# Four modulation chunks made ahead, twenty beside the norms of the two mixers

### Which function is being tuned?

```python
silu_c = jax.nn.silu(c)
silu_cc = jax.nn.silu(c_ctx)
for i in range(DEPTH):            # DEPTH = 2, D = 1024
    mod_l = jnp.split((silu_c @ ada_w[i] + ada_b[i])[:, None, :], 6, axis=-1)
    mod_c = jnp.split(silu_cc @ ada_w[i] + ada_b[i], 6, axis=-1)
    h_l = ada_modulate(x, norm_mix[i], mod_l[0], mod_l[1])       # 512 latent tokens
    h_c = ada_modulate(ctx_s, norm_mix[i], mod_c[0], mod_c[1])   # 256 context tokens
    ... # layer 0: RWKV-7 mixer, layer 1: gated linear attention (GLA)
    x = x + mod_l[2] * y_l
    x = x + mod_l[5] * peer(ada_modulate(x, norm_ffn[i], mod_l[3], mod_l[4]), ...)
    ... # the same for the context, except in the last layer
return rms_norm(x, final_norm)

def ada_modulate(x, g, shift, scale):
    return rms_norm(x, g) * (1 + scale) + shift
```

### What does the change do?

The stage `modulation` makes four chunks, 0 to 3, without a loop, in one stage with the preparation of the conditioning; each chunk's weights come in two halves, with a semaphore for each. The other 20 chunks are jobs of `norm_modulate`: 12 beside the norm of layer 0's mixer (4 behind each pair of tiles), 8 beside that of layer 1's (3, 3 and 2). A job has one of three weight buffers; SyncE loads the biases of all jobs ahead of the first tiles, and stores the rows behind the last load. On TensorE and VectorE the jobs stand between the pairs, in program order; ScalarE has no part in them.

```diff
--- before.py
+++ after.py
@@ -49,6 +49,10 @@
 RING = 10
 BIG_NEG = -3.0e38
 
+MOD_CHUNKS = DEPTH * 6 * D // ADA_BLOCK
+MOD_FIRST = 4
+MOD_BESIDE = (tuple(range(4, 16)), tuple(range(16, MOD_CHUNKS)))
+
 SEGMENTS = ((0, 0, CTX_TILES), (1, CTX_TILES, TILES))
 
 
@@ -159,11 +163,13 @@
-        k.update(ident=ident, eps=eps, masks=masks)
-        modulation(nc, t, mod)
+        cond_act = sb("cond_act", [P, KD, 2])
+        k.update(ident=ident, eps=eps, masks=masks, cond_act=cond_act)
+        modulation(nc, t, k, mod)
         if stop == "mod": return
         for layer in range(DEPTH):
-            norm_modulate(nc, t, k, layer, "norm_mix", 0, t["x_all"] if layer == 0 else xs, mod, h_tok, h_feat, need_tok=False)
+            norm_modulate(nc, t, k, layer, "norm_mix", 0, t["x_all"] if layer == 0 else xs, mod, h_tok, h_feat, need_tok=False,
+                          jobs=MOD_BESIDE[layer])
...
-def modulation(nc, t, mod):
-
-    NB, UN = ADA_BLOCK, 6
+def mod_views(t, mod):
+
+    return (t["ada_b"].rearrange("l (g n) -> (l g) n", n=ADA_BLOCK),
+            mod.rearrange("r l (g n) -> (l g) r n", n=ADA_BLOCK))
+
+
+def modulation(nc, t, k, mod):
+
+
+    NB, UN = ADA_BLOCK, MOD_FIRST
+    act = k["cond_act"]
+    bias, rows = mod_views(t, mod)
     with ExitStack() as held:
         def sb(name, shape, dt=F32):
             return held.enter_context(nc.sbuf_tensor(name, shape, dt))
         cond = sb("cond", [P, KD, 2])
         sig = sb("sig", [P, KD, 2])
-        act = sb("cond_act", [P, KD, 2])
         w = [sb(f"ada_w{i}", [P, KD, NB]) for i in range(UN)]
         b = [sb(f"ada_b{i}", [2, NB]) for i in range(UN)]
         o = [sb(f"mod_o{i}", [2, NB]) for i in range(UN)]
         ps = [held.enter_context(nc.psum_tensor(f"mod_ps{i}", [2, NB], F32)) for i in range(UN)]
-        with stage(nc, "loaded", "sig_done", "act_done") as (block, loaded, sig_done, act_done):
+        halves = (slice(0, KD // 2), slice(KD // 2, KD))
+        with stage(nc, *[f"w_loaded{i}{half}" for i in range(UN) for half in range(2)], "b_loaded", "loaded", "sig_done",
+                   "act_done", "multiplied", "added", "stored") as (block, *sems):
+            w_loaded, (b_loaded, loaded, sig_done, act_done, multiplied, added, stored) = sems[:2 * UN], sems[2 * UN:]
+
             @block.sync
             def _(sp):
                 sp.dma_start(cond[:, :, :], t["cond"]).then_inc(loaded, 16)
+                for i in range(UN):
+                    for half, ks in enumerate(halves):
+                        sp.dma_start(w[i][:, ks, :], t["ada_w"][i, :, ks, :]).then_inc(w_loaded[2 * i + half], 16)
+                for i in range(UN):
+                    sp.dma_start(b[i][:, :], bias[i:i + 1].broadcast_to([2, NB])).then_inc(b_loaded, 16)
+                for i in range(UN):
+                    sp.wait_ge(added, i + 1)
+                    sp.dma_start(rows[i], o[i][:, :]).then_inc(stored, 16)
+                sp.wait_ge(stored, 16 * UN)
 
             @block.scalar
...
@@ -227,85 +254,43 @@
             def _(dve):
                 dve.wait_ge(sig_done, 1)
                 dve.tensor_tensor(act[:, :, :], cond[:, :, :], sig[:, :, :], ALU.mult).then_inc(act_done, 1)
-                dve.wait_ge(act_done, 1)
...
-            def passes(eng, step):
-                step(eng, 0)
-                with eng.Fori(1, n_passes) as p:
-                    step(eng, p)
-
...
-            def load_step(sp, p):
+                dve.wait_ge(b_loaded, 16 * UN)
                 for i in range(UN):
-                    if not first(p):
-                        sp.wait_ge(added, (p - 1) * UN + i + 1)
-                    chunk = bass.ds(p * UN + i, 1)
-                    sp.dma_start(w[i][:, :, :], t["ada_w"][chunk].rearrange("o p k n -> p (o k) n")
-                                 ).then_inc(w_loaded[i], 16)
-                    sp.dma_start(b[i][:, :], bias[chunk].broadcast_to([2, NB])).then_inc(w_loaded[i], 16)
-
-            def tensor_step(pe, p):
+                    dve.wait_ge(multiplied, i + 1)
+                    dve.tensor_tensor(o[i][:, :], ps[i][:, :], b[i][:, :], ALU.add).then_inc(added, 1)
+
+            @block.tensor
+            def _(pe):
+                pe.wait_ge(act_done, 1)
                 for i in range(UN):
-                    pe.wait_ge(w_loaded[i], p * 32 + 32)
-                    if not first(p):
-                        pe.wait_ge(added, (p - 1) * UN + i + 1)
                     for c in range(KD):
+                        if c % (KD // 2) == 0:
+                            pe.wait_ge(w_loaded[2 * i + c // (KD // 2)], 16)
                         last = pe.matmul(ps[i][:, :], act[:, c, :], w[i][:, c, :], start=(c == 0), stop=(c == KD - 1))
                     last.then_inc(multiplied, 1)
...
-def norm_modulate(nc, t, k, layer, gain, which, xs, mod, h_tok, h_feat, need_tok, ahead=()):
...
+    ident, eps, act = k["ident"], k["eps"], k["cond_act"]
+    bias, rows = mod_views(t, mod)
+    JOB_BUFS = 3
...
+        job_w = [sb(f"{tag}jw{n}", [P, KD, ADA_BLOCK]) for n in range(JOB_BUFS if jobs else 0)]
+        job_b = [sb(f"{tag}jb{n}", [2, ADA_BLOCK]) for n in range(len(jobs))]
+        job_o = [sb(f"{tag}jo{n}", [2, ADA_BLOCK]) for n in range(len(jobs))]
+        job_ps = [held.enter_context(nc.psum_tensor(f"{tag}jps{n}", [2, ADA_BLOCK], F32)) for n in range(JOB_BUFS if jobs else 0)]
...
@@ -313,9 +298,60 @@
...
+            PAIRS_HERE = sum(hi - lo for _, lo, hi in segments) // 2
+            jobs_of = [[m for m in range(len(jobs)) if m * PAIRS_HERE // max(len(jobs), 1) == n] for n in range(PAIRS_HERE)]
+
+            def pairs_and_jobs(eng, step, job_step):
+
+                if not jobs:
+                    over_pairs(eng, step, segments)
+                    return
+                n = 0
+                for seg, lo, hi in segments:
+                    for ii in range(lo // 2, hi // 2):
+                        step(eng, ii, n, seg)
+                        for m in jobs_of[n]:
+                            job_step(eng, m)
+                        n += 1
+
+            def job_tensor(pe, m):
+                buf = m % JOB_BUFS
+                pe.wait_ge(jw_loaded[buf], 16 * (m // JOB_BUFS + 1))
+                if m >= JOB_BUFS:
+                    pe.wait_ge(j_added, m - JOB_BUFS + 1)
+                for c in range(KD):
+                    last = pe.matmul(job_ps[buf][:, :], act[:, c, :], job_w[buf][:, c, :], start=(c == 0), stop=(c == KD - 1))
+                last.then_inc(j_multiplied, 1)
+
+            def job_vector(dve, m):
+                if m == 0:
+                    dve.wait_ge(jb_loaded, 16 * len(jobs))
+                dve.wait_ge(j_multiplied, m + 1)
+                dve.tensor_tensor(job_o[m][:, :], job_ps[m % JOB_BUFS][:, :], job_b[m][:, :], ALU.add).then_inc(j_added, 1)
+
+            def loads(sp):
+
+                if not jobs:
+                    over_pairs(sp, load_step, segments)
+                    return
+                ends = [min(JOB_BUFS + len(jobs) * n // PAIRS_HERE, len(jobs)) for n in range(PAIRS_HERE - 1)] + [len(jobs)]
+                n, m = 0, 0
+                for seg, lo, hi in segments:
+                    for ii in range(lo // 2, hi // 2):
+                        load_step(sp, ii, n, seg)
+                        while m < ends[n]:
+                            if m >= JOB_BUFS:
+                                sp.wait_ge(j_multiplied, m - JOB_BUFS + 1)
+                            sp.dma_start(job_w[m % JOB_BUFS][:, :, :], t["ada_w"][jobs[m]]).then_inc(jw_loaded[m % JOB_BUFS], 16)
+                            m += 1
+                        n += 1
...
@@ -338,7 +374,14 @@
-                over_pairs(sp, load_step, segments)
+                for m, chunk in enumerate(jobs):
+                    sp.dma_start(job_b[m][:, :], bias[chunk:chunk + 1].broadcast_to([2, ADA_BLOCK])).then_inc(jb_loaded, 16)
+                loads(sp)
+                for m, chunk in enumerate(jobs):
+                    sp.wait_ge(j_added, m + 1)
+                    sp.dma_start(rows[chunk], job_o[m][:, :]).then_inc(j_stored, 16)
+                if jobs:
+                    sp.wait_ge(j_stored, 16 * len(jobs))
...
@@ -402,7 +445,7 @@
...
-                over_pairs(sc, lambda sc, *at: in_turn(scalar_part, sc, *at), segments)
+                pairs_and_jobs(sc, lambda sc, *at: in_turn(scalar_part, sc, *at), lambda sc, m: None)
...
             @block.vector
             def _(dve):
...
                 dve.wait_ge(factored, len(segments))
-                over_pairs(dve, lambda dve, *at: in_turn(vector_part, dve, *at), segments)
+                pairs_and_jobs(dve, lambda dve, *at: in_turn(vector_part, dve, *at), job_vector)
 
             @block.tensor
             def _(pe):
-                over_pairs(pe, lambda pe, *at: in_turn(tensor_part, pe, *at), segments)
+                pairs_and_jobs(pe, lambda pe, *at: in_turn(tensor_part, pe, *at), job_tensor)
 
```

(32 more changed lines are left out.)

### Where does the old version spend its time?

One profiled execution on the slowest core, in us unless ns is written; L12 is line 12 of the kernel. 1 busy time (PEld: TensorE's weight loads), 2 busy tenths in 40 slices (PEclk: granted clock), 3 DMA queues, 4 the chain that ended last, 5 costly groups with the idle time before them and its releaser, 6 DMA issues. The chain is left out here.

```text
span 6067.3 us, 90383 instructions
## 1 busy us (share of the span) xinstructions
PE 4727.6 (78%) x32848; PEld 2665.0 (44%) x32848; DVE 3254.0 (54%) x6982; ACT 1367.2 (23%) x4068; POOL 1478.9 (24%) x1404
## 2 busy tenths in 40 slices
PE   8698888896746878787877877597863887878776
PEld 1244788786433334343433433254632434434332
DVE  0333555553546757576675754473335665757544
ACT  0102333331012222222222222212401222222222
POOL 0000000000003434344443444200000443434443
PEclk9799999998868999899998999898786999999898
DMA  8444222225657999899999999733125999999998
GB/s 337 150 114 138 68 77 66 66 81 156 206 213 302 411 383 414 365 417 419 380 418 371 420 399 420 283 112 88 59 104 205 376 410 385 412 386 408 406 420 345
DMA packets 548602, 1696.99 MB, mean 280 GB/s; under 512 B 69282, under 2 KB 345042, under 8 KB 378708
## 3 DMA queue, kind: packets, MB, share of 16 engines
q0 software_dynamic: 184320, 1342.26, 53.9%
q1 hardware_dynamic: 309204, 312.50, 15.8%
q10 hardware_dynamic: 54656, 36.81, 1.9%
HBM read 1587.52 MB, written 103.96 MB: 279 GB/s over the span
## 5 line engine op out<-in xcount | busy, mean ns | idle before, releaser
L2157 PE MATMUL pe_sum<-pe_ring,pe_spread 128*128 128x512 f32 x5120 | 2464.6, 638 | 737.1 <-ACT pe_spread L2207 737.0
L2344 DVE CUSTOM_DVE_ANT_0 pe_junk<-pe_ring,pe_h 128x1024 f32<-128x1024 f32 x1280 | 1569.5, 1226 | 1166.0 <-DMA pe_ring<-in_experts,pe_ix 1133.5
L2157 PEld LDWEIGHTS pe_sum<-pe_ring,pe_spread 128*128 128x128 f32 x5120 | 1015.2, 204 | 2139.2 <-issue 1184.6
L2101 POOL DMA_INDIRECT pe_ring<-in_experts,pe_ix x1180 | 1323.8, 1122 | 1895.1 <-PE pe_sum L2157 1682.6
L2199 ACT ACTIVATE pe_ge<-pe_dots 128x4 f32<-128x4 f32 x320 | 65.7, 205 | 2282.0 <-DVE pe_dots L2344 2282.0
L2101 POOL DMA_INDIRECT pe_ring<-in_experts,pe_chosen x100 | 99.7, 997 | 1303.5 <-DVE pe_chosen L2305 1183.8
L2207 ACT ACTIVATE pe_spread<-ident,pe_w 128x128 f32<-128x128 f32 x1280 | 410.0, 391 | 30.0 <-ACT pe_w L2202 1.2
L2136 PE MATMUL pe_pq<-pe_hT,pe_wq 128*128 128x128 f32 x2560 | 299.5, 279 | 49.4 <-DMA pe_hT<-scratch_h_feat 49.4
L2136 PEld LDWEIGHTS pe_pq<-pe_hT,pe_wq 128*128 128x128 f32 x2560 | 298.4, 196 | 65.9 <-DMA pe_hT<-scratch_h_feat 38.8
L2202 ACT ACTIVATE pe_w<-pe_ga,pe_ge 128x1 f32<-128x1 f32 x1280 | 273.0, 284 | 10.7 <-ACT pe_ge L2199 0.4
L898 POOL COPY rk_value<-rk_raw 128x256 f32<-128x256 f32 x24 | 9.6, 400 | 1042.0 <-POOLq L62 601.2
(11 more groups left out here) (297 smaller groups left out, 4998.0 us busy)
## 6 DMA issues: line engine op xcount, KB each, us to landing
ada_w<-in_ada_w SPq DMA_DIRECT2D x24, 2048.0 KB
rk_raw<-scratch_parts SPq DMA_DIRECT2D x48, 512.0 KB, 4.9
scratch_parts<-pj_o SPq DMA_DIRECT2D x42, 512.0 KB, 3.7
pe_ring<-in_experts,pe_ix POOLq DMA_INDIRECT x1180, 11.8
pe_wq<-in_peer_wq SPq DMA_DIRECT2D x16, 1024.0 KB, 14.1
scratch_mb<-rk_mbo SPq DMA_DIRECT2D x48, 256.0 KB, 3.1
gc_w<-in_gla_w_in SPq DMA_DIRECT2D x24, 512.0 KB, 4.3
rs_map<-scratch_mb SPq DMA_DIRECT2D x22, 512.0 KB, 9.2
```

What stands on the lines that cost most here:

```text
L2101: pool.indirect_dma_start(ring[j % RING][:, :], None, table, bass.IndirectOffsetOnAxis(ap=index[:, j:j + 1], axis=0)).then_inc(gathered[j ...
L2157: last = pe.matmul(sums[half][:, :], spread_w[o % DIAGS][:, :], ring[o % RING][:, D + half * 512:D + half * 512 + 512], start=(o == 0), st ...
L2344: dve.tensor_tensor_reduce(junk[:, :], ring[j % RING][:, 0:D], h[:, :], 1.0, 0.0, ALU.mult, ALU.add, dots[:, j:j + 1]).then_inc(dotted, 1)
```

### How long did it take before?

| what | value |
|---|---|
| time, median of 3 runs | 6073.38 us (6064.6 to 6077.46) |
| time of the profiled execution | 6069.08 us |
| its span in the profile | 6067.3 us |
| TensorE busy in the span | 4727.6 us (78%) |
| the modulation's products, 384 matmul instructions (L259) | 166.6 us busy, 16.1 us idle ahead of them |
| granted TensorE clock, 16 to 183 us | 1.00 |
| granted TensorE clock, 183 to 236 us (first norm) | 0.53 |

### What was predicted before the run?

TensorE was taken to bound the kernel where the change acts, its work unchanged; 142 us saved less 77 and 48 left 17, less 4 for the clock. Forecast 6060 us, between 6046 and 6074 in eight cases of ten.

### Did it help?

The edit cost 0.72% of the run time.

The changed kernel took 6115.08 us (median of five, 6099.69 to 6118.08) against 6068.5 us of the kernel before, run beside it (five, 6056.45 to 6077.46): ratio 1.0072, 95% interval 1.0054 to 1.0091. It is slower by 0.7%. The profiled execution took 6110.68 us with a span of 6108.9 us, 41.6 us longer than the span before.

A forecast was written before the change was run, and what follows sets the result against it.

The forecast's parts named there:

- The modulation's own stage: Modulation stage before the first norm: start at 11 us, four chunks in 29 us, next stage at 44, 142 us earlier.
- The first mixer's norm: Layer 0's mixer norm with twelve jobs: 8.2 us a pair, 27.5 us for four jobs; 53.7 to about 130 us.
- The bias loads: First norm: twelve loads of about 0.4 us, issued ahead of the tiles, cost some 3 us.
- The second mixer's norm: Layer 1's mixer norm with eight jobs: grows likewise, by 48 us.
- The clock takes 4 us from the gain: TensorE in the six groups of jobs: each may begin at a granted clock near 0.5; 4 us taken off.
- The sum: Modulation stage and both mixers' norms: 142 - 77 - 48 = 17 us saved, before 4 us for the clock.
- The way to a slower kernel: Jobs beside the norms: pauses keep clock low, seven of twenty chunks at half speed, about 6108 us; slower by over 0.2%: 0.07.

### Why was the prediction wrong?

The forecast was 6060 us, 0.2% faster, between 6046 and 6074 us; the changed kernel took 6115.08 us, 46.6 us more than the kernel before beside it. The main cause is in no line of the diff. TensorE's instructions arrive by DMA in blocks, packets of 16.4 KB. Ahead of the loop of RWKV chunks (in layer 0's mixer, ten passes of two steps) TensorE's program now holds 16 chunks and three pairs of tiles written out instead of 12 and two, so that the instruction to which the loop jumps back lies 18 instructions ahead of the end of a block instead of some 172. TensorE then stands still twice at each of the nine jumps back instead of once: 18 pauses, 74.4 us, instead of nine, 40.7 us. In each second pause one packet of instructions arrived, and work went on 1.3 to 1.6 us behind it. With what TensorE lost in clock (busy 751.6 us instead of 745.0, granted clock 0.93 instead of 0.95) the stage took 902.1 us instead of 861.6. With ten tiny products put ahead of it that do nothing but shift the program by 40 instructions, the changed kernel took 6076.68 us, with three, which shift it too little, 6114.13. And the kernel before, with no chunk moved, took 6146.56 us with 38 such products, against 6075.22 without; with 46, which carry the target past the end of the block, it took 6078.52.

Point by point:

- **The modulation's own stage: a start at 11 us, four chunks in 29 us, the next stage at 44 us, 142 us saved.** Right: 11.06, 29.58 and 44.06 us, 142.2 us saved.
- **The first mixer's norm grows by 77 us, from 53.7 to about 130, because VectorE takes the jobs in order and a pair still runs ahead of them.** Right: by 77.5 us, to 131.2. The gap was as described: TensorE ended a group of chunks, waited 3.42 us for VectorE, transposed two tiles, and took up the next group. The bias loads cost less than the 3 us allowed: the first transpose came 19.5 us behind the stage's first load instead of 18.1.
- **The second mixer's norm grows by 48 us.** Nearly: by 50.3.
- **The clock takes 4 us from the gain.** Too small: the six groups took 28.35, 28.96, 29.27, 22.08, 22.41 and 15.71 us, 146.8 us together, at granted clocks of 0.97, 0.95, 0.94, 0.94, 0.93 and 0.88, where 20 chunks at 6.86 us, the distance of two bias adds within a group, are 137.2, so about 9.6 us. That the total still came out, 14.4 us saved in the three stages where the sum had 13 to 17, is in part luck: other terms were too dear by some 7 us together. One was the bias loads, by some 1.6 us; the record doesn't split the rest. The transposes between the groups ran partly at the higher clock (1.09 us for eight instead of 1.97) and gained nothing by it: from one group to the next it was 7.97 us in the first norm both times, as the second tile's transposes waited for VectorE.
- **The sum ends there.** This is the step that failed. The sum of 142 us saved less 77 and 48 took every stage without a changed line at its old length, without a reason given. They were 56 us longer: 40.5 the RWKV chunk loop, 11.2 the GLA chunks, the rest small.
- **The way to a slower kernel was a low clock through much of the jobs, 6108 us.** The time was near that, the mechanism was not it: the first group of four chunks took 28.35 us where the full clock gives 27.4, so nearly all of it ran at 2.4 GHz (granted clock 0.97). Over all 20 chunks the clock cost 9.6 us, where that way wanted 48.

The row that could have warned is in the trace of the kernel before: nine waits of TensorE on nothing but "issue", 40.7 us, ahead of the same line. It says that this loop pays for its jumps back. What it would cost to move it couldn't be read there.

What stays open is the other 11.2 us, in the GLA chunks. The waits of its matmul instructions on "issue" were 2.2 us before and after. But the stage took 240.3 us in the kernel before and 241.2 when only SBUF addresses were moved, and 246.8 and 251.4 us with 46 and 38 tiny products, kernels in which no chunk was moved; the changed kernel had 251.5 us, with three such products 252.4 and with ten 248.8. These are single profiles, but the two kernels with an unshifted TensorE program are the two shortest, so a shifted program seems enough for a loss of that size. How it acts there was not shown: the delay builds up in small steps over the whole stage, and TensorE was busy for 183.2 us with its 888 matmul instructions before and for 188.6 after, at a granted clock of 0.78 in both. With ten products the changed kernel's profile still has 11.9 us won in the touched stages, but its other stages are 17.6 us longer than before: 8.5 in the GLA chunks, 4.3 in the RWKV projection, 4.1 in the RWKV chunk loop, the rest small. So it ends a little behind the kernel before (ratio 1.0012) and not ahead of it.

### What carries over to other kernels?

When code ahead of a long loop grows or shrinks, the loop can change its time though none of its lines did; compare the stages that were not touched before explaining the ones that were. A wait on "issue" ahead of a loop's first instruction marked a loop that paid for its jump back. If there are twice as many such waits as jumps, shift the program by a few dozen instructions that do nothing, in an idle stretch, before judging the change, and look at the waits again: 40 instructions cured the changed kernel, 12 did not, and 152 spoiled the kernel before. And work put between pairs of tiles on engines that keep to program order hid little: 20 chunks that take 137.2 us by themselves lengthened their new stages by 127.8 us.

### What did the runs show of the hardware?

TensorE stood still for 4.2 to 4.8 us at each jump back of a loop whose two steps are some 3,400 of its instructions (848 matmul instructions and as many weight loads a step), and 3.3 to 5.4 us again where the next block of instructions began 6 to 20 instructions behind the target. Where it began further off, by some 170 instructions or more, in the kernel before with and without 46 tiny products or moved addresses and in the changed one with ten, the second pause was gone; the first stayed in all seven kernels. The packet that ended a second pause of the changed kernel began 2.9 to 3.7 us after TensorE had taken up work behind the jump, took 1.2 us, and another 1.3 to 1.6 us passed until TensorE went on; 18 instructions, 2.0 us of transposes, don't reach that far. Shifting the program by whole products moved the pause exactly with it, from behind nine to behind three matmul instructions. I had not expected an unchanged loop to differ by 62 us (861.6 to 923.9) through the place of its instructions alone.
